# A hybrid attention and convolution layer on eight cores: gate groups moved late, two input loads asked for later, and ones matmuls in TensorE's first pauses

**Trace summary.** The page is one execution under the profiler, slowest core; times in us unless marked ns, Lnnn a source line. Parts: engine busy times, 40 slices in busy tenths (PEclk is TensorE's granted clock), DMA queues, the critical chain, the costliest instruction groups (busy, mean ns, idle before and its releaser), DMA issues.

```text
span 1078.6 us, 20715 instructions; the slowest of 8 cores (1075.2 to 1078.6 us)
## 1 busy us (share of the span) xinstructions
PE 1014.9 (94%) x7455; PEld 584.0 (54%) x7455; DVE 658.9 (61%) x1172; ACT 562.0 (52%) x844; POOL 145.9 (14%) x167
## 2 busy tenths in 40 slices
PE   2899999899999679999999999999999999999995
PEld 0455567465665546555555555555555555555553
DVE  2575421577777557665565798888888887123334
ACT  3445644667676556345545566666666665012111
POOL 0000010000000000000000144434444435000000
PEclk9999999999999989999999999999999999999998
DMA  9686675813324587030000022222221114802334
GB/s 209 184 222 190 159 122 111 199 31 90 57 64 63 96 199 192 1 60 1 1 1 1 0 40 40 39 41 39 40 39 33 32 37 75 141 2 63 63 63 125
DMA packets 53603, 85.38 MB, mean 79 GB/s; under 512 B 28032, under 2 KB 41472, under 8 KB 51456
## 3 DMA queue, kind: packets, MB, share of 16 engines
q0 software_dynamic: 10320, 35.68, 20.1%
q1 hardware_dynamic: 43184, 48.39, 16.7%
HBM read 107.14 MB, written 12.58 MB: 111 GB/s over the span
## 4 chain that ended last, share of the span: by engine, by line
PE 87%; DVE 4%; ACT 4%; issue 2%; DMA 2%; DVEq 0%; ACTq 0%; SPq 0%
PE psall L525 57%; PE psall L905 14%; PE psall L731 5%; PE psall L651 5%; PE psall L551 5%; PE psall L625 2%; DMA xs<-xb 2%; ACT p L1016 1%; DVE hN L1239 1%; ACT rec L998 1%; DVE p L1330 0%; DVE hf L1222 0%; DVE attnT L1313 0%; DVE xres L1463 0%; DVE t L1263 0%
## 5 line engine op out<-in xcount | busy, mean ns | idle before, releaser
L525 PE MATMUL psall<-hf,wup 128*128 128x412 bf16 (+1 forms) x1760 | 308.3, 336 | 0.3 <-DVE tg L1453 0.3
L525 PEld LDWEIGHTS psall<-hf,wup 128*128 128x128 bf16 x1760 | 170.4, 97 | 137.9 <-issue 0.7
L1563 POOL TENSOR_TENSOR act<-tg,tv 128x410 bf16<-128x410 f32 (+1 forms) x110 | 116.2, 1056 | 313.4 <-ACT tg L1175 313.4
L905 PE MATMUL psall<-act,wdn 128*128 128x410 bf16 (+1 forms) x880 | 155.4, 336 | 0.0
L905 PEld LDWEIGHTS psall<-act,wdn 128*128 128x128 bf16 x880 | 85.8, 97 | 67.8
L1187 ACT ACTIVATE tv<-psall,vecs 128x410 f32<-128x410 f32 (+1 forms) x110 | 76.1, 692 | 64.2 <-PE psall L525 64.2
L1449 DVE SCALAR_TENSOR_TENSOR tv<-psall,vecs,tv 128x410 f32<-128x410 f32 (+1 forms) x110 | 70.7, 643 | 47.2 <-ACT tv L1187 47.2
L1187 ACT ACTIVATE tg<-psall,vecs 128x410 f32<-128x410 f32 (+1 forms) x110 | 76.0, 691 | 38.2 <-PE psall L525 38.2
L525 PE MATMUL psall<-hown,wb 128*128 128x410 bf16 (+1 forms) x480 | 93.5, 341 | 0.9 <-ACT qT L962 0.7
L1481 DVE TENSOR_TENSOR xres<-psall,xres 128x410 f32<-128x410 f32 (+1 forms) x40 | 23.3, 584 | 105.0 <-PE psall L905 105.0
L1199 ACT ACTIVATE sqz<-xres 128x410 bf16<-128x410 f32 (+1 forms) x40 | 21.3, 543 | 126.7 <-DVE xres L1481 126.7
(11 more groups left out here) (139 smaller groups left out, 1341.4 us busy)
## 6 DMA issues: line engine op xcount, KB each, us to landing
wup<-w_up POOLq DMA_DIRECT2D x22, 512.0 KB, 5.2
xs<-xb SPq DMA_DIRECT2D x7, 1536.0 KB, 11.3
yT<-xres SPq DMA_DIRECT2D x16, 410.0 KB, 5.6
wdn<-w_down POOLq DMA_DIRECT2D x8, 704.0 KB, 13.8
xres<-xT SPq DMA_DIRECT2D x3, 1640.0 KB, 22.1
xs<-xb SPq DMA_DIRECT2D x4, 1024.0 KB, 6.3
vscr<-vst SPq DMA_DIRECT2D x32, 128.0 KB, 7.5
V<-vscr SPq DMA_DIRECT2D x8, 512.0 KB, 8.1
```

The costliest lines, as they stand in the source:

```text
L525: m = t.matmul(out, lhsT=lhsT, rhs=rhs, start=i == 0, stop=i == len(pairs) - 1)
L905: x = t.matmul(bank(b, n), lhsT=wdn3[oc][:, q, :], rhs=act_of(j, q)[:, 0:n], start=q == 0, stop=q == NPAIR - 1)
L1563: g.tensor_tensor(out=act_of(j, q)[:, 0:n], in0=tg[i % 3][:, 0:n], in1=tv[i % 3][:, 0:n], op=ALU.mult).then_inc(s_ab, 1)
```

**Old kernel.**

- time, median of 3: 1079.92 us (1079.78 to 1080.54)
- the profiled execution's own time: 1080.12 us
- its span, slowest core: 1078.6 us
- spans of the eight cores: 1075.2 to 1078.6 us
- TensorE busy: 1014.9 us, 94%
- VectorE busy: 658.9 us, 61%
- ScalarE busy: 562.0 us, 52%
- GpSimd busy: 145.9 us, 14%
- chain that ended last: PE 87%, DVE 4%, ACT 4%, issue 2%, DMA 2%

**Reference program.**

```python
def layer(x, mem):                        # x (4, 4096, 1024), mem (4, 256, 1024)
    h = rms_norm(x, g_mix)
    q, k, v, gate_b, gate_c, x_in = split(h @ w_in)          # six parts of 512 columns
    attn = merge(dilated_window_attention(q, k, v, rel_bias, w, d)
                 for w, d in ((128, 1), (512, 4), (2048, 16)))   # 8 heads of 64, by denominators
    conv = gate_b * causal_dwconv(gate_c * x_in, w_short_conv)   # width 3, 512 channels
    x = x + concat(rms_norm(attn, g_attn), rms_norm(conv, g_conv)) @ w_out
    x = x + cross_attention(rms_norm(x, g_xattn), rms_norm(mem, g_mem))   # 4 heads, 256 tokens
    up = causal_dwconv(rms_norm(x, g_ffn) @ w_up, w_ffn_conv) + b_ffn_conv
    gate, val = split(up)
    x = x + (silu(gate) * val) @ w_down
    return rms_norm(x, g_final)
```

**Patch.** Three things are done. The gate groups are dealt out anew: rounds 0 to 2 take two gate groups, all later rounds one each, and the last three groups come after the rounds, among the first block of the output projection; the work on VectorE and ScalarE, the loads of the output and gate weights and of the residual x follow that order. The last channel block's gate weights get three buffers of their own (`wb_last`). Key weights and x block 2 are asked for only when x block 0 has landed. And TensorE does 64, 24 and 28 matmuls of `ones` by `ones`, whose result nobody reads, after the first statistics matmul and around the second one.

```diff
@@ -377,18 +382,18 @@
     bcx_items = [(what, oc, j) for oc, j in conv_units for what in "CXB"]
     bcx_no = {it: g_ + 1 for g_, it in enumerate(bcx_items)}
     N_BCX, N_CV = len(bcx_items), len(conv_units)
-    FILL_END = N_RD - 5
-    twice = [R for R in range(FILL_END) if group_of[R] is not None and group_of[R][1] != "x" and not group_of[R][2]]
-    twice = twice[0:N_BCX - 2 - FILL_END]
-    fill_of, left_ = {}, bcx_items[2:]
-    for R in range(FILL_END):
+    N_LATE = 3
+    n_fill = N_BCX - 2 - N_LATE
+    twice = [R for R in range(N_RD) if group_of[R] is None][0:n_fill - N_RD]
+    fill_of, left_ = {}, bcx_items[2:N_BCX - N_LATE]
+    for R in range(N_RD):
         take_ = 1 + (R in twice)
         fill_of[R], left_ = left_[0:take_], left_[take_:]
     assert not left_


     prod_at, taps_at = {}, {}
-    for oc, j in conv_units:
+    for oc, j in conv_units[:-1]:
         at = {what: -1 for what in "CXB"}
         for R in fill_of:
             for what, oc_, j_ in fill_of[R]:
...
@@ -570,9 +576,20 @@
             e, v_ = ev_no[j, what, k]
             free[b] = (s_ea1, v_) if e == "act" else (s_ed1, v_)

+        def idle_turns(count):
+
+            for _ in range(count):
+                t.matmul(bank(7, 128), lhsT=ones, rhs=ones, start=True, stop=True)
+
         for j, what, k in PROG:
             if what == "st":
+                if k == 1:
+                    idle_turns(24)
                 stat1(k)
+                if k == 0:
+                    idle_turns(64)
+                if k == 1:
+                    idle_turns(28)
             elif what in ("V", "K", "Q", "M"):
                 group(j, what, k)
...
@@ -581,8 +598,12 @@
             g_ = bcx_no[what, oc, j]
             b = take(F_BANK[(g_ - 1) % 2])
             t0, n = CB[j]
-            pe.wait_ge(d_wb[oc % 2], 16 * (oc // 2 + 1))
-            w3 = wb3[oc % 2][:, 8 * "BCX".index(what):8 * "BCX".index(what) + 8, :]
+            if oc == 3:
+                pe.wait_ge(d_wbl, 48)
+                w3 = wb_last["BCX".index(what)]
+            else:
+                pe.wait_ge(d_wb[oc % 2], 16 * (oc // 2 + 1))
+                w3 = wb3[oc % 2][:, 8 * "BCX".index(what):8 * "BCX".index(what) + 8, :]
             run(bank(b, n), [(w3[:, kc, :], hown3[:, kc, t0 - H0:t0 - H0 + n]) for kc in range(8)]).then_inc(s_bg, 1)
             m = cv_no[oc, j]
             free[b] = {"B": (s_cv1, m), "C": (s_c1, m), "X": (s_u1, m)}[what]
...
@@ -746,32 +769,36 @@
                 qk(R + 1)
             for it in fill_of.get(R, []):
                 bcx(*it)
-            if R == N_RD - 3:
+            if R == R_ST:
                 ostat(0, 0)
-            if R == N_RD - 2:
-                pe.wait_ge(s_mx, 1)
-                pe.wait_ge(d_wout, 16)
-                for oc in range(2):
-                    half_of(0, 0, oc, take(bank_no["op", 0, oc]))
             if group_of[R] is not None:
                 av(R)
                 if group_of[R][1] == "x":
                     for b in O_BANK:
                         free[b] = (s_at, grp_no[R])
-        for oc in range(2, 7):
+
+        def conv_half(oc):
             half_of(0, 0, oc, take(bank_no["op", 0, oc]))
-            if oc == 3:
-                ostat(0, 1)
-        ostat(1, 0)
-        pe.wait_ge(s_mx, 2)
+
+        bcx(*bcx_items[-3])
+        bcx(*bcx_items[-2])
+        pe.wait_ge(s_mx, 1)
+        pe.wait_ge(d_wout, 16)
+        conv_half(0)
+        ostat(0, 1)
+        bcx(*bcx_items[-1])
+        for oc in range(1, 6):
+            conv_half(oc)
         for oc in range(8):
-            b = bank_no["op", 0, oc]
+            half_of(0, 1, oc, bank_no["op", 0, oc]).then_inc(s_og, 1)
+            free[bank_no["op", 0, oc]] = (s_oadd, oc + 1)
+            if oc == 0:
+                ostat(1, 0)
+                conv_half(6)
+            if oc == 1:
+                conv_half(7)
             if oc == 6:
                 ostat(1, 1)
-            if oc == 7:
-                half_of(0, 0, oc, take(b))
-            half_of(0, 1, oc, b).then_inc(s_og, 1)
-            free[b] = (s_oadd, oc + 1)


         def folded(b, m):
...
@@ -1048,8 +1077,6 @@
         for R in range(N_RD):
             if R - 1 in grp_no:
                 recip_of(R - 1)
-            if R == N_RD - 3:
-                ors(0, 0)
             if R + 1 < N_RD:
                 exps(R + 1)
             for what, oc, j in fill_of.get(R, []):
...
@@ -1057,8 +1084,10 @@
                     c_copy(oc, j)
             if R % 13 == 5 and R // 13 < 3:
                 table(R // 13 + 1)
-            if R == N_RD - 4:
+            if R == R_SQ:
                 osq(0, 0)
+            if R == R_ST:
+                ors(0, 0)


         def evac_A():
...
@@ -1128,6 +1157,7 @@
         act.wait_ge(s_at, N_GR - 5)
         a.activation(out=sqo_a0[:, 0:3, 0:n0], in_=attnT3[:, 0:3, 0:n0], func=AF.Square)
         recip_of(N_RD - 1)
+        c_copy(3, NCB - 1)
         act.wait_ge(s_at, N_GR)
         a.activation(out=sqo_a0[:, 3, 0:n0], in_=attnT3[:, 3, 0:n0], func=AF.Square).then_inc(s_osq, 1)
         ors(0, 1)
...
@@ -1340,15 +1376,14 @@
                 weigh(n)
             if R - 1 in grp_no:
                 finish(R - 1)
-            for u in taps_at.get(R, []):
-                conv_taps(*u)
-            if R == N_RD - 2:
-                onorm(0, 0)
+            if R < N_RD - 1:
+                for u in taps_at.get(R, []):
+                    conv_taps(*u)

         def oadd(j, ocs=range(8)):
             e0, n = EB[j]
-            dve.wait_ge(d_xres[j], 16)
             for oc in ocs:
+                dve.wait_ge(d_xres[j], 32 if j == 0 else 16)
                 dve.wait_ge(s_og, 8 * j + oc + 1)
                 o = xall3[:, oc, e0:e0 + n]
                 v.tensor_tensor(out=o, in0=ps(("op", j, oc), n), in1=o, op=ALU.add).then_inc(s_oadd, 1)
...
@@ -1407,8 +1442,18 @@
             v.tensor_scalar(out=hf3[0][:, :, 0:2], in0=hf3[0][:, :, 0:2], scalar1=vcol(C_FLAG), scalar2=None,
                             op0=ALU.mult).then_inc(s_hf, 1)

+        onorm(0, 0)
         finish(N_RD - 1)
+        for u in taps_at.get(N_RD - 1, []):
+            conv_taps(*u)
+        for R in sorted(prod_at):
+            if R >= N_RD:
+                for u in prod_at[R]:
+                    conv_prod(*u)
+        conv_u(3, NCB - 1)
         onorm(0, 1)
+        conv_taps(3, NCB - 1)
+        conv_prod(3, NCB - 1)
         oadd(0, range(0, 2))
         onorm(1, 0)
         oadd(0, range(2, 5))
...
@@ -1505,6 +1550,7 @@

         m_no = sorted((pg_no[key], key[2]) for key in pg_no if key[1] == "M")
         load_w(G_V)
+        pool.wait_ge(d_x[0], 16)
         load_w(G_K)
         for j, what, k in PROG:
             if what == "h":
...
@@ -1531,17 +1577,20 @@
         for i in range(NVST):
             pool.wait_ge(d_vst[i], 16 * (N_TILE // NVST))
         g.dma_start(out=tab[3], in_=tbh[:, 1536 * 3:1536 * 4]).then_inc(d_tab3, 16)
-        for oc in (2, 3):
-            pool.wait_ge(s_bg, bcx_no["B", oc - 2, NCB - 1])
-            load_wb(oc)
-
-
+        pool.wait_ge(s_bg, bcx_no["B", 0, NCB - 1])
+        load_wb(2)
+        pool.wait_ge(s_bg, bcx_no["B", 1, NCB - 1])
+        pool.wait_ge(s_qk, hp_bt[1])
+        for i in (1, 2, 0):
+            g.dma_start(out=wb_last[i], in_=w_bcx_d[384:512, 1024 * i:1024 * i + 1024].rearrange("p (a b) -> p a b", a=8)).then_inc(d_wbl, 16)
+
+        pool.wait_ge(s_av, hp_av[2])
+        g.dma_start(out=w_xqT3, in_=w_xqT_d).then_inc(d_wxq, 16)
         pool.wait_ge(s_bg, bcx_no["B", 2, NCB - 1])
         pool.wait_ge(s_p, hp_bt[2])
         g.dma_start(out=w_out3, in_=w_out_d).then_inc(d_wout, 16)
-        pool.wait_ge(s_av, hp_av[2])
-        g.dma_start(out=w_xqT3, in_=w_xqT_d).then_inc(d_wxq, 16)
         pool.wait_ge(s_av, N_AV)
+        pool.wait_ge(s_oadd, 8)
         g.dma_start(out=w_xo3, in_=w_xo_d).then_inc(d_wxo, 16)
...
@@ -1599,6 +1648,7 @@
         load_x(0)
         sy.dma_start(out=vecs, in_=vecs_d[:, :]).then_inc(d_vecs, 16)
         load_x(1)
+        sp.wait_ge(d_x[0], 16)
         load_x(2)
         for j, what, k in PROG:
             if what == "h" and norm_no[k] + 3 <= len(NL):
...
@@ -1628,11 +1678,20 @@


         sp.wait_ge(s_qk, N_BT)
-        sp.wait_ge(s_cv1, N_CV)
-        for j, (e0, n) in enumerate(EB):
-            if j == 2:
-                sp.wait_ge(s_ost, 2)
-            sy.dma_start(out=xall3[:, :, e0:e0 + n], in_=xT[:, :, E0 + e0:E0 + e0 + n]).then_inc(d_xres[j], 16)
+        sp.wait_ge(s_bg, bcx_no["B", 3, NCB - 2])
+
+        def load_res(j, e0, e1):
+            sy.dma_start(out=xall3[:, :, e0:e1], in_=xT[:, :, E0 + e0:E0 + e1]).then_inc(d_xres[j], 16)
+
+        load_res(0, N_TAIL, EB[0][1])
+        load_res(1, EB[1][0], EB[2][0])
+        sp.wait_ge(s_bg, N_BCX)
+        load_res(0, 0, N_TAIL)
+        sp.wait_ge(s_ost, 2)
+        load_res(2, EB[2][0], EB[3][0])
+        sp.wait_ge(s_k1, 3 * N_CV)
+        load_res(3, EB[3][0], EB[4][0])
+        load_res(4, EB[4][0], NE)
```

(30 more changed lines are left out.)

**Outcome.** The edit hardly moved the run time (+0.28%).

The change makes the kernel slightly slower. The median is 1084.12 us against 1080.59 us for the kernel before, timed in the same rounds; the ratio is 1.0028 with a 95% interval of 1.0017 to 1.0040. 1073.0 us was forecast. The ratio is that of the means, without one execution of 1177.9 us in which four cores ran at a lower clock.

A forecast was written before the change was run, and what follows sets the result against it. The start was taken as bound by DMA, then x block 1's chain to its normed form; attention's end by TensorE's wait and low clock. Gains 4.6 + 2.4 = 7.0 us from 1079.9 gave 1072.9, predicted as 1073.0, range 1068.0 to 1078.0.

The forecast's parts named there:

- 4.6 us gained at the start: Start: 3.0 us from x block 1 landing earlier plus 1.6 us from full clock, all inherited by TensorE.
- 2.4 at the end of attention: Gate groups dealt out anew: 2.4 - 3.5 + 6.5 - 3 = 2.4 us gained.
- the 0.7 MB that I let move ahead of x block 1: Start: key weights and x block 2 move behind x block 1; 0.7 MB at 231 GB/s gains 3.0 us.
- 1.6 us from a full clock over 32 to 38 us: Start: ones matmuls raise the granted clock from 0.74 to 1.00; 6.00 x 0.26 = 1.6 us gained.
- 2.4 us over eleven: Early round pairs: each shortens from 8.60 to 8.38 us without one gate group; 11 x 0.22 = 2.4 us gained.
- 1.5 was forecast: First rounds: the three doubled ones grow by about 1.5 us.
- 2 was: Before the last rounds: the two full pairs grow by about 2 us.
- forecast 3.5 us gained: Last rounds and after: 6.5 us of wait and low clock vanish, 3 us of VectorE's added conv unit is exposed.
- the 3 us that the sum charged: Between attention and second output block: VectorE's added conv unit, about 5.5 us, partly hidden, 3 us counted as exposed.
- the strongest way to the other side: Rounds stay chain-bound, VectorE's unit delays output block two by 5.5 us, start returns only 2 us; about 1083; slower 0.07.
- 6.5 us of vanished wait and low clock: Last rounds: lose TensorE's 4.54 us wait for the normalised conv half and about 2 us of low clock.
- the 1083 us that I gave for the slower side: Whole kernel: time if rounds stay chain-bound, VectorE's unit counts fully and the start returns 2 us; slower 0.07.

The follow-up runs named there:

- the last run: Changed kernel with the conv product, the block-1 statistics and the 12 residual columns all moved earlier; 1076.7 us against 1080.01 for the kernel before, ratio 0.9963 (0.9950 to 0.9976).

**Why the prediction was wrong.**

A time of 1073.0 us was forecast, from 4.6 us gained at the start and 2.4 at the end of attention. Measured was a ratio of 1.0028 (1.0017 to 1.0040), 1084.12 us against 1080.59.

**Main cause.** The late gate groups make the kernel slower, because of three places in the new order that hold TensorE up between attention and output block 1. TensorE stood 4.00 us for a bank and 1.7 us for the squares that the norm of block 1 needs; the third, a late load, showed once these two were shortened. With everything of the change but its start the ratio was 1.0033 (1.0020 to 1.0046). With the same late groups and the changed start, but the last-but-one conv unit's product ahead of the last attention finish on VectorE, the block-1 statistics earlier on TensorE and 12 residual columns ahead of block 1 in the load queue, it was 0.9963 (0.9950 to 0.9976). The same groups stand in the same places in both kernels; the order of these three items is worth about 7 us. In the traces the idle time and low clock between the last rounds and output block 1 are 7.7 us in the changed kernel (5.65 and 2.06, medians of the cores) and 0.7 us with the three items moved. What each of the three is worth by itself was not resolved.

**The start: forecast 4.6 us gained, found none.** The failed step is the 0.7 MB that I let move ahead of x block 1. With the two later requests alone the ratio was 1.0006 (0.9996 to 1.0016): key weights and x block 2 had passed only at about 30 us before the change too, each in order behind what its queue carried first. High DMA share and a late landing say that bandwidth is short, not who takes it. The other term, 1.6 us from a full clock over 32 to 38 us, did occur as a clock of 1.00 on six of eight cores, but with the ones matmuls alone the ratio was 0.9997 (0.9983 to 1.0010): the second statistics matmul came 0.9 us later after the first value matmul (6.57 against 5.66), and only 0.4 came back up to the end of the context blocks (61.19 against 61.56). The failed step there is that the ones matmuls were taken to cost nothing and the clock they won was priced on one core, whose 0.74 was one of values from 0.66 to 0.99 on the eight. Whether the new start costs anything is open: in four executions it took 190.05 to 191.55 us up to the first gate group, the old one 189.84 to 190.39 in three.

**The early rounds: right in size for a pair.** I said that a pair of rounds shortens by 0.22 us for a group taken out, 2.4 us over eleven. The median pair went from 8.62 to 8.37 us. The stretch with the pairs fell by 4.1 us, because two of the steps between head pairs, which I had not counted, shortened by about 1 us each. With half of the matmuls left out of further groups a pair stayed at 8.37 us: the groups taken out run beside the passage of the output banks through ScalarE and VectorE, 2.65 us of work on the chain (0.70, 0.64 and 1.31). The three doubled first rounds cost 2.3 us where 1.5 was forecast; the two pairs before the last rounds cost 0.7 where 2 was.

**The last rounds and after: forecast 3.5 us gained, found 3.0 us lost.** From the third step-4 value round of the last head pair to output block 1 the kernel took 38.43 us before and 41.47 after. The failed step is the 3 us that the sum charged for what the new order exposes between attention and block 1. It named VectorE's added conv unit for it, and that unit's full length as the strongest way to the other side. What held TensorE was another item, the product of the conv unit before it: TensorE waited 4.00 us for the bank that this product frees, with 1.7 us of low clock behind (median), because the product stood in VectorE's list after a finish for which VectorE waited 2.37 us. Another 2.06 us went before block 1. The sum had a second fault: I credited 6.5 us of vanished wait and low clock and never charged the TensorE work that moved in, 8.8 us more of it (23.9 to 32.6). But 14.5 us of waiting and low clock stood in this stretch before, more than twice what I had counted. With the three items moved, the same work took 34.4 us, 4.0 less than before, so the 3.5 us forecast were there to be had; that this is close is luck, as two terms of the sum were off against each other. With the product alone moved the ratio was 1.0017 (1.0006 to 1.0029), since the wait then passed to the norm of block 1 and the residual load. Of the 1083 us that I gave for the slower side, 1084.12 is near, but by other terms.

**Where each core stops matters.** With the product moved alone, the spans of the cores in the profile ran from 1071.7 to 1079.3 us, and the cores at the upper end had a stretch of low clock after 404 us. A stand of about 3 us just before output block 1 cost one core the clock and another not, and the slowest core sets the time; the sum made for one core did not allow for that.

**What to carry to other kernels.**

A wait that vanishes pays only if the work put into it does not merely carry the same microseconds elsewhere: charge every moved group at full price where it arrives, and credit it where it left only by what the chain there gives back. When work is moved late, follow its consumers on the other engines' in-order lists and in the load queues: here one product, one statistics matmul and 48 KB in the wrong place turned a gain of 0.37% into a loss of 0.28%. Asking later for a transfer that already stands behind the urgent one in its queue takes nothing out of its way.

**What the runs showed of the hardware.**

On core 1 of the changed kernel, sixty-four small matmuls that ended 3.62 us before the real work did not keep the clock: sixteen value matmuls then took 6.29 us. In the kernel before with the ones matmuls alone added, where the gap on core 1 was 2.92 us, the same sixteen took 3.61 us:

```profile
11.37 5.08 PE L576 MATMUL psall<-ones 128*128 128x128 bf16 x64
19.37 3.61 PE L551 MATMUL psall<-w_in,hN 128*128 128x512 bf16 x16 [2.92 <-DMA w_in<-w_in]
```

The length of the gap alone does not decide this: in later runs with the same start, sixteen took 3.61 us on a core with a gap of 3.20 us and 5.30 on one with a gap of 2.12. The same was seen before output block 1. On core 2 of the changed kernel, and on core 2 of the kernel with the product moved, TensorE stood 1.71 us and then this long:

```profile
410.60 0.85 PE L754 MATMUL psall<-convT,w_out_sb 128*128 128x410 bf16 x4 [1.35 <-DVE attnT L1331]
```

```profile
406.18 1.52 PE L754 MATMUL psall<-convT,w_out_sb 128*128 128x410 bf16 x4 [1.32 <-DVE attnT L1331]
```

The first kept the full clock (0.85 us for four matmuls), the second fell to 1.2 GHz (1.52 us). A pause of TensorE is therefore worth its length and, on some cores or on all, more for a stretch at 1.2 GHz behind it: 1.4 to 2.8 us behind the wait of 4.00 us, on all eight cores. The Trainium skill's page "TensorE: Matmul & The Clock Gate", section "Part 1: The HAM clock gate", says that the throttled state is the default and that activity releases it; the fall to 1.2 GHz behind the 4.00 us wait, where eight matmuls took 2.89 us in place of 1.56, agrees.

A load of 48 KB took 11.1 us to land when it was asked for after 3.2 MB in the same queue, and 8.8 us, on the slowest core of the last run, after 1.6 MB: in this queue the small transfer waited for what stood before it.
